# Slot products in three passes, key turns one slot later, stores during the scores, and two first loads in place of three

## The chip, the cores and the metric

The program runs on the eight cores of one Trainium2 chip. Each core runs the same instructions on its own share of the tokens, and no core waits for another. A core has TensorE (PE) for matrix products, VectorE (DVE), ScalarE (ACT) and GpSimd (POOL) for elementwise work, and SyncE (SP), which here issues nearly all DMAs. The engines run side by side and wait for one another on semaphores. The time is that of the slowest core in microseconds (us) on the device.

## What is computed

One step of a one-layer streaming encoder: a prompt of 1024 tokens and eight streams of 16 new tokens with caches, model width 1024.

```python
h = x + W_out( concat[ SWA-GQA-with-sinks(n1 x) , DiffAttn(n1 x) ] )
h = h + CrossAttn(n2 h, memory K/V)      # 4 heads over 256 memory tokens
h = h + W_down( relu(W_up n3 h)^2 )
y = final_rmsnorm(h)
# DiffAttn: softmax(q1 k1) - lam * softmax(q2 k2), a frame reads all chunks up to its own
# rmsnorm(x, g) = x * rsqrt(mean(x*x) + eps) * g
```

The layer also returns the keys and values that it made (`diff_k`, `diff_v`, `swa_k`, `swa_v`, `mem_k`, `mem_v`). Everything is in float32.

## The kernel before

**Tiling.** Each core owns 128 prompt tokens and 16 tokens of one stream, 144 columns together (`OWN`), in `h`, as eight tiles of 128 features. For its attention it needs keys and values of the other seven groups of 128 tokens as well; it computes them itself. These seven groups are the "slots" 1 to 7.

**Units.** All weights are cut into 61 units of 1024 x 256 (1 MB), loaded in order into ten buffers `w_raw`. Units 0 and 1 give the keys of the differential heads (`U_KB`), 2 the windowed keys and values (`U_KVA`), 3 to 6 the queries, 7 and 8 the values (`U_VB`), 9 to 12 the memory keys, then output, cross-attention and the MLP. A step `own t` is the product of one half unit with the core's own tokens in plain float32.

**Products of the slots** are made from halves: a factor is split into a part in a shorter float format, `x_hi` (or `w_hi`, `both_hi`), by ACT, and the rest, `x_lo` (`w_lo`, `both_lo`), by DVE or by DVE and POOL. A product is then hi x hi + hi x lo + lo x hi, with eight steps k over the features for each of the three. The step `slot u n` multiplies slot n with unit u. For slots 1 and 2 and units 0 and 1 a step stands alone (`split_products`): eight steps k of each kind, one kind after another. For slots 3 to 7 the units 0 and 1, and for all slots the units 7 and 8, are taken together with 512 columns, and the loop over k does the three kinds in turn:

```python
for k in range(KD):
    weights(u, k)
    weights(u + 1, k)
    mm(out, hi[:, k, :], both_hi[:, :, k, :], k == 0, False)
    of_first = mm(out, hi[:, k, :], both_lo[:, :, k, :], False, False)
    last = mm(out, lo[:, k, :], both_hi[:, :, k, :], False, k == KD - 1)
```

`x_slot n` makes `x_hi` and `x_lo` of slot n; `x_sum n` its norm. `slot_out u n` turns the product into rotated keys: DVE writes `slot_a` (line 1505) and twice `slot_b` (1511), POOL adds them to `slot_k` (1735). `kt u n` is the turn of these keys by PE (line 847, a product with the identity `ident`), which ACT copies into `kt`. `perm u` and `vt u` are small products for the own keys and values. All the small products (`kt`, `perm`, `vt`, `so`, `rb`, the later turns) share the PSUM banks 4 and 5, one after the other, and a bank is free only when ACT or DVE has read it.

**Order.** `schedule()` writes one list of steps out by hand. `big` adds a large product and lets the steps that were put off by `later(delay, ...)` in when so many large products have passed; `add` adds a step at once. `with_splits()` puts the loads and splits (`hi`, `lo`) of the units in between by a rough clock. Every engine walks this one list and does its own part of each step, so a step's place in it is its place on each engine's queue, and an engine that waits holds up everything behind it.

**The start.** SP issues `x_own` in two halves into `h`, then the head of `table` (norm weights `gains` and `ident`, 84 KB), then unit 0 in four parts (`w_first`), slot 1, unit 1, slot 2, the rest of the table, and so on. PE runs 16 products with ones to warm up and then `own 0`.

**The stores** of keys and values (`store kv`) stand behind the scores of the stream's differential heads (`E_SDIFF`), after the last slot. ACT may split unit 11 only when all eight stores have landed, as its `w_hi` lies over `v`; SP loads the memory caches behind the same count. In ACT's queue behind that split stand the copy of `o_small` (product `AVs`), the squares `o_sq` and two further splits; then `root` (POOL) and the scaling of `o_rows` and `o_small` (DVE), which the turn `To` on PE takes.

## Time and profile before

| | |
|---|---|
| three runs | 414.04, 434.14, 434.75 us (median 434.14) |
| profiled execution | 414.81 us, span of the slowest core 413.0 us |
| spans of the eight cores | 408.0 to 413.0 us |
| busy: PE, DVE, ACT, POOL | 398.8, 138.4, 127.4, 59.5 us |
| moved by DMA | 81.85 MB, mean 198 GB/s |
| chain that ended last | PE 94% |

The span runs from a core's first instruction to its last; the time has what lies around it too. Busy time says how long an engine had an instruction at work, not that it worked at its best. In the rows below a time is in us from the start of the span, and what stands in square brackets at the end of a timeline row is how long the engine stood idle before it and who released it. L843 is the line of the matrix product in a helper, L847 that of the turn, L1170 that of ACT's copy, so such rows are told apart by their tiles.

### The profile page before, as it was taken

The page shows a single profiled execution, that of the slowest core. Times are in us where ns is not written, and L with a number is a line of the kernel's source. Part 1 is how long each engine was busy: PE and PEld are TensorE (multiplying, and loading weights), DVE is VectorE, ACT ScalarE, POOL GpSimd, SP SyncE. Part 2 cuts the span into 40 slices and gives each one's busy share as a digit, 9 for nine tenths or more (in the row PEclk, how much of TensorE's full clock was granted, in tenths as well). Part 3 has the DMA queues.
Part 4 walks back from the last instruction along what each step waited for, and adds up shares of the span by engine and source line. Part 5 has one row for each costly group of instructions (what it writes and reads, how often), then busy time and mean ns, then how long its engine had stood idle before and what let it go on. Part 6 is the DMA issues. An engine that isn't in the chain of part 4 may idle for free.

```text
span 413.0 us, 8185 instructions; the slowest of 8 cores (408.0 to 413.0 us)
## 1 busy us (share of the span) xinstructions
PE 398.8 (97%) x3037; PEld 373.0 (90%) x3037; DVE 138.4 (34%) x322; ACT 127.4 (31%) x299; POOL 59.5 (14%) x89
## 2 busy tenths in 40 slices
PE   7998999999999999998999999999999999999994
PEld 7997978999777788888999999999999999999993
DVE  3866652378354504744316312012111110000002
ACT  4724550174345425650435013231111112101100
POOL 0051242232000002251314100021000000000000
PEclk9998999999999999999999999999999999999998
DMA  7999355463003366999787732599998888880001
GB/s 223 315 361 311 101 124 179 122 186 103 2 0 103 103 194 168 257 324 321 249 236 235 269 103 102 188 283 332 347 334 313 272 289 248 270 287 17 0 2 57
DMA packets 16182, 81.85 MB, mean 198 GB/s; under 512 B 2736, under 2 KB 4544, under 8 KB 7696
## 3 DMA queue, kind: packets, MB, share of 16 engines
q1 hardware_dynamic: 15856, 81.04, 62.2%
q8 instruction: 25, 0.41, 0.4%
q10 hardware_dynamic: 288, 0.30, 0.2%
q14 instruction: 13, 0.11, 0.1%
HBM read 79.73 MB, written 1.70 MB: 197 GB/s over the span
## 4 chain that ended last, share of the span: by engine, by line
PE 94%; DMA 1%; ACT 1%; issue 1%; DVE 1%; POOL 0%; SPq 0%; DVEq 0%; ACTq 0%; POOLq 0%
PE banks L843 90%; PE banks L847 3%; DMA w_raw<-in_w_first 1%; ACT w_hi L1170 1%; ACT o_sq L1353 0%; DVE y L1662 0%; POOL root L1693 0%; DVE rstd L1657 0%; SPq L765 0%; POOL slot_k L1735 0%; DVE slot_b L1511 0%; DVE slot_a L1505 0%; SPq L766 0%; ACT rope_b L1202 0%; ACT o_small L1170 0%
## 5 line engine op out<-in xcount | busy, mean ns | idle before, releaser
L843 PE MATMUL banks<-act_a,w_raw 128*128 128x144 f32 x928 | 116.4, 286 | 0.5 <-DMA w_raw<-in_w_first 0.5
L843 PEld LDWEIGHTS banks<-act_a,w_raw 128*128 128x128 f32 x928 | 114.9, 190 | 1.0 <-issue 0.6
L843 PE MATMUL banks<-hidden,w_raw 128*128 128x144 f32 x512 | 63.0, 286 | 0.0
L843 PEld LDWEIGHTS banks<-hidden,w_raw 128*128 128x128 f32 x512 | 62.9, 190 | 0.0
L843 PE MATMUL banks<-both_hi,x_hi 128*128 128x512 f32 (+1 forms) x128 | 44.0, 379 | 0.1
L843 PE MATMUL banks<-both_hi,x_lo 128*128 128x512 f32 (+1 forms) x128 | 42.7, 369 | 0.0
L843 PE MATMUL banks<-both_lo,x_hi 128*128 128x512 f32 (+1 forms) x128 | 42.6, 369 | 0.0
L843 PE MATMUL banks<-act_b,w_raw 128*128 128x144 f32 x256 | 31.7, 286 | 0.0
L1704 POOL TENSOR_TENSOR w_lo<-w_raw,w_hi 128x256 fp32r<-128x256 f32 x16 | 19.0, 1193 | 87.2 <-ACT w_hi L1170 87.2
L843 PEld LDWEIGHTS banks<-act_b,w_raw 128*128 128x128 f32 x256 | 31.5, 190 | 0.0
L843 PEld LDWEIGHTS banks<-both_hi,x_hi 128*128 128x128 f32 x128 | 22.6, 191 | 4.6 <-issue 0.8
L1252 ACT ACTIVATE hidden<-hidden 128x144 f32<-128x144 f32 x32 | 10.0, 321 | 53.6 <-DVE hidden L1403 53.6
L1446 DVE TENSOR_TENSOR w_lo<-w_raw,w_hi 128x768 fp32r<-128x768 f32 x16 | 17.1, 1081 | 28.0 <-ACT w_hi L1170 28.0
L843 PEld LDWEIGHTS banks<-both_hi,x_lo 128*128 128x128 f32 x128 | 22.6, 192 | 4.1
L843 PEld LDWEIGHTS banks<-both_lo,x_hi 128*128 128x128 f32 x128 | 22.5, 191 | 3.6
L1403 DVE SCALAR_TENSOR_TENSOR hidden<-banks,rstd 128x144 f32<-128x144 f32 x32 | 9.6, 307 | 46.3 <-PE banks L843 46.1
L1170 ACT ACTIVATE w_hi<-w_raw 128x1024 fp32r<-128x1024 f32 x16 | 16.0, 1048 | 21.2 <-DMA w_raw<-in_w 12.8
L1182 ACT ACTIVATE projected<-h 128x144 f32<-128x144 f32 x23 | 7.2, 311 | 49.3 <-DVE h L1461 49.3
L1461 DVE TENSOR_TENSOR h<-banks,h 128x144 f32<-128x144 f32 x7 | 2.2, 308 | 52.7 <-PE banks L843 52.7
L843 PE MATMUL banks<-xm_hi,w_hi 128*128 128x256 f32 x64 | 18.6, 290 | 0.6 <-POOL w_lo L1704 0.5
L843 PE MATMUL banks<-w_hi,xm_hi 128*128 128x256 f32 x64 | 18.7, 293 | 0.0
L1551 DVE TENSOR_REDUCE negmax<-banks 128x1 f32<-128x1024 f32 (+2 forms) x10 | 10.5, 1087 | 24.2 <-PE banks L843 24.2
(217 smaller groups left out, 532.4 us busy)
## 6 DMA issues: line engine op xcount, KB each, us to landing
w_raw<-in_w SPq DMA_DIRECT2D x60, 1024.0 KB, 7.1
x_raw<-in_x_slots SPq DMA_DIRECT2D x7, 512.0 KB, 10.0
x_rows<-in_x_rows SPq DMA_DIRECT2D x7, 512.0 KB, 8.9
w_raw<-in_w_first SPq DMA_DIRECT2D x4, 256.0 KB, 5.9
ck_diff<-in_ck_diff SPq DMA_DIRECT2D x1, 1024.0 KB, 5.7
xm_raw<-in_mem SPq DMA_DIRECT2D x1, 1024.0 KB, 5.7
cv_diff<-in_cv_diff SPq DMA_DIRECT2D x1, 1024.0 KB, 5.6
mem_rows<-in_mem_rows SPq DMA_DIRECT2D x1, 1024.0 KB, 5.5
```

Of the source, the lines that this page charges most:

```text
L843: return nc.tensor.matmul(out, lhs, rhs, start=start, stop=stop, skip_group_check=True)
L847: return nc.tensor.transpose(out, src, ident[0:n, 0:n])
L1170: return nc.scalar.activation(out, src, ACT.Copy, **kw)
L1182: nc.scalar.activation(projected[:, i % 4, :], src, ACT.Square).then_inc(s_hsq, 1)
L1252: nc.scalar.activation(hidden[:, x[2], :], hidden[:, x[2], :], ACT.Square).then_inc(s_hid, 1)
L1403: V.scalar_tensor_tensor(hidden[:, t, :], bank(("st", "up", t))[:, 0:OWN], 0.0, rstd, ALU.max, ALU.mult)\
L1446: last = V.tensor_tensor(lo[:, ks], raw[:, ks], hi[:, ks], ALU.subtract)
L1461: V.tensor_tensor(h[:, t, :], ps, h[:, t, :], ALU.add).then_inc(s_dve_free, 1)
L1551: V.tensor_reduce(negmax[:, k, 0:1], s[:, 0:w], AX.X, ALU.max, negate=True)\
L1704: G.tensor_tensor(w_lo(u)[:, ks], w_raw[RAW[u][0]][:, ks], w_hi(u)[:, ks].bitcast(F32), ALU.subtract).then_inc(s_wlo_pool, 1)
```

## The change

Four things are changed; what is computed stays as it was.

1. Products of slots that take two units together run in three passes over k: all hi x hi, then all hi x lo, then all lo x hi. The wait for `x_lo` stands ahead of the third pass, and the waits for the halves of the weights ahead of the matmul that reads them.
2. The turns `kt 0 2` and `kt 1 2` come behind slot 3 and those of slot 4 behind slot 5; `slot_out 0 2` comes ahead of `x_slot 3`.
3. `store kv` comes behind slot 2 of the values, during the scores of the own tokens.
4. Norm weights, own tokens and identity lie in one tile `own_in`, loaded in two DMAs; the third is gone. Slot 1 is loaded in two halves and split in two copies, and the first pass of `slot 0 1` waits for the second copy only at k = 4.

```diff
-        later(1, "kt", u, n)
+        later(2 if (u, n) == (0, 2) else 1, "kt", u, n)
...
-            later(2 if n == 3 else 1 if n < SLOTS else 2 + u, "kt", u, n)
+            later(2 if n in (3, 4) else 1 if n < SLOTS else 2 + u, "kt", u, n)
...
     slot_out(1, 1)
+    slot_out(0, 2)
     add("x_slot", 3)
-    slot_out(0, 2)
     slot(1, 2)
...
-    then = {3: [("load", "ck_diff")], 4: [("load", "mem")], 5: [("load", "cv_diff")],
+    then = {2: [("store", "kv")], 3: [("load", "ck_diff")], 4: [("load", "mem")], 5: [("load", "cv_diff")],
...
-    scores(E_SDIFF); add("mem_in", 0); add("mem_in", 1); add("store", "kv")
+    scores(E_SDIFF); add("mem_in", 0); add("mem_in", 1)
...
+OWN_PARTS = (0, 5 * KD + KD * OWN // 2, 5 * KD + KD * OWN + P)
...
-        h = sb("h", [P, KD, OWN])
+        own_in = sb("h", [P, 5 * KD + KD * OWN + P])
+        gains = own_in[:, 0:5 * KD].rearrange("p (g k) -> p g k", g=5)
+        h = own_in[:, 5 * KD:5 * KD + KD * OWN].rearrange("p (k t) -> p k t", k=KD)
+        ident = own_in[:, 5 * KD + KD * OWN:]
...
+                    if n == 1:
+                        for half in range(2):
+                            ks = slice(4 * half, 4 * half + 4)
+                            sp.dma_start(x_raw[:, 0, ks], a["x_slots"][0][:, ks]).then_inc((s_xslot[0], s_xslot_rest)[half], 16)
+                        return
...
-                            ks = slice(n * KD // X_PARTS, (n + 1) * KD // X_PARTS)
-                            sp.dma_start(h[:, ks, :], a["x_own"][:, ks, :]).then_inc(s_xown[n], 16)
-                        sp.dma_start(table[:, 0:TABLE_HEAD], a["table"][:, 0:TABLE_HEAD]).then_inc(s_gain, 16)
+                            cs = slice(OWN_PARTS[n], OWN_PARTS[n + 1])
+                            sp.dma_start(own_in[:, cs], a["x_own"][:, cs]).then_inc(s_xown[n], 16)
...
-                        sp.dma_start(table[:, TABLE_HEAD:], a["table"][:, TABLE_HEAD:]).then_inc(s_table, 16)
+                        sp.dma_start(table, a["table"]).then_inc(s_table, 16)
...
-                    pe.wait_ge(s_xhi, n)
                     for k in range(KD):
+                        if n == 1 and k == 0:
+                            pe.wait_ge(s_xhi_first, 1)
+                        elif k == (4 if n == 1 else 0):
+                            pe.wait_ge(s_xhi, n)
...
-                        if not alone:
+                        if u == U_KVA:
                             once(("slot", n), s_xlo, n)
                         hi, lo = x_hi[:, n - 1], x_lo[:, n - 1]
                         if x in TOGETHER_WITH:
+                            once(("x_hi", n), s_xhi, n)
                             for k in range(KD):
-                                weights(u, k)
-                                weights(u + 1, k)
+                                once(("hi", u, k // 4), s_whi, HALF_HI["hi", u, k // 4] + 1)
+                                once(("hi", u + 1, k // 4), s_whi, HALF_HI["hi", u + 1, k // 4] + 1)
                                 mm(out, hi[:, k, :], both_hi[:, :, k, :], k == 0, False)
+                            for k in range(KD):
+                                once(("lo", u, k // 4), s_wlo, HALF_LO["lo", u, k // 4] + 1)
+                                once(("lo", u + 1, k // 4), s_wlo, HALF_LO["lo", u + 1, k // 4] + 1)
                                 of_first = mm(out, hi[:, k, :], both_lo[:, :, k, :], False, False)
+                            of_first.then_inc(s_product, 1)
+                            once(("slot", n), s_xlo, n)
+                            for k in range(KD):
                                 last = mm(out, lo[:, k, :], both_hi[:, :, k, :], False, k == KD - 1)
-                            of_first.then_inc(s_product, 1)
...
-                        once("ident", s_gain, 16)
+                        once("ident", s_xown[X_PARTS - 1], 16)
...
-                        copy(x_hi[:, n - 1], x_raw[:, n - 1]).then_inc(s_xhi, 1)
+                        if n == 1:
+                            copy(x_hi[:, 0, 0:4], x_raw[:, 0, 0:4]).then_inc(s_xhi_first, 1)
+                            act.wait_ge(s_xslot_rest, 16)
+                            copy(x_hi[:, 0, 4:], x_raw[:, 0, 4:]).then_inc(s_xhi, 1)
+                        else:
+                            copy(x_hi[:, n - 1], x_raw[:, n - 1]).then_inc(s_xhi, 1)
...
-                            if n == 0:
-                                dve.wait_ge(s_gain, 16)
```

On PE, from `slot 1 2` on (rows with 256 columns are slots 1 and 2, with 512 slot 3; `slot_k` rows are the key turns, two for each step). Before:

```order
L843 MATMUL banks<-both_hi,x_hi 128x256 x8
L843 MATMUL banks<-both_lo,x_hi 128x256 x8
L843 MATMUL banks<-both_hi,x_lo 128x256 x8
L847 MATMUL banks<-table,slot_k 128x128 x4
L843 MATMUL banks<-both_hi,x_hi 128x512
L843 MATMUL banks<-both_lo,x_hi 128x512
L843 MATMUL banks<-both_hi,x_lo 128x512
```

The last three rows come eight times, and then the turn `kt 1 2`. After:

```order
L850 MATMUL banks<-both_hi,x_hi 128x256 x8
L850 MATMUL banks<-both_lo,x_hi 128x256 x8
L850 MATMUL banks<-both_hi,x_lo 128x256 x8
L854 MATMUL banks<-h,slot_k 128x128 x2
L850 MATMUL banks<-both_hi,x_hi 128x512 x8
L850 MATMUL banks<-both_lo,x_hi 128x512 x8
L850 MATMUL banks<-both_hi,x_lo 128x512 x8
L854 MATMUL banks<-h,slot_k 128x128 x4
L850 MATMUL banks<-act_a,w_raw_118 128x144 x16
L854 MATMUL banks<-h,slot_k 128x128 x4
```

The turn of `kt 1 1` alone stands ahead of slot 3 now, the four of slot 2 behind it, and the three kinds of products stand in blocks of eight. (In the changed kernel the identity is a part of the tile named `h`.)

On DVE at the same place, from `slot_out 1 1` on. Before:

```order
L1505 SCALAR_TENSOR_TENSOR slot_a<-banks,rstd_slot,slot_rope 128x256
L1511 SCALAR_TENSOR_TENSOR slot_b<-banks,rstd_slot,slot_rope 128x4x32 x2
L1451 TENSOR_TENSOR x_lo<-x_raw,x_hi 128x1024
L1505 SCALAR_TENSOR_TENSOR slot_a<-banks,rstd_slot,slot_rope 128x256
L1511 SCALAR_TENSOR_TENSOR slot_b<-banks,rstd_slot,slot_rope 128x4x32 x2
L1505 SCALAR_TENSOR_TENSOR slot_a<-banks,rstd_slot,slot_rope 128x256
L1511 SCALAR_TENSOR_TENSOR slot_b<-banks,rstd_slot,slot_rope 128x4x32 x2
```

After:

```order
L1523 SCALAR_TENSOR_TENSOR slot_a<-banks,rstd_slot,slot_rope 128x256
L1529 SCALAR_TENSOR_TENSOR slot_b<-banks,rstd_slot,slot_rope 128x4x32 x2
L1523 SCALAR_TENSOR_TENSOR slot_a<-banks,rstd_slot,slot_rope 128x256
L1529 SCALAR_TENSOR_TENSOR slot_b<-banks,rstd_slot,slot_rope 128x4x32 x2
L1469 TENSOR_TENSOR x_lo<-x_raw,x_hi 128x1024
L1523 SCALAR_TENSOR_TENSOR slot_a<-banks,rstd_slot,slot_rope 128x256
L1529 SCALAR_TENSOR_TENSOR slot_b<-banks,rstd_slot,slot_rope 128x4x32 x2
```

The second pair `slot_a`, `slot_b`, which is `slot_out 0 2`, has moved ahead of `x_lo` of slot 3.

On PE from `perm 2` (the first row) on. Before, the turns of slot 4 and the start of slot 5 (`vt 2` behind it is the rows of 128 and 16 rows of `projected`):

```order
L843 MATMUL banks<-projected,table 128x144
L847 MATMUL banks<-table,slot_k 128x128 x4
L843 MATMUL banks<-both_hi,x_hi 128x512
L843 MATMUL banks<-both_lo,x_hi 128x512
L843 MATMUL banks<-both_hi,x_lo 128x512
```

From the last matmul of slot 5 to the first of slot 6, before:

```order
L843 MATMUL banks<-both_hi,x_lo 128x512
L847 MATMUL banks<-table,projected 128x128
L847 MATMUL banks<-table,projected 16x128
L847 MATMUL banks<-table,slot_k 128x128
L843 MATMUL banks<-both_hi,x_hi 128x512
```

All four turns of slot 4 stood ahead of slot 5. After, the whole stretch:

```order
L850 MATMUL banks<-projected,table 128x144
L850 MATMUL banks<-both_hi,x_hi 128x512 x8
L850 MATMUL banks<-both_lo,x_hi 128x512 x8
L850 MATMUL banks<-both_hi,x_lo 128x512 x8
L854 MATMUL banks<-h,projected 128x128
L854 MATMUL banks<-h,projected 16x128
L854 MATMUL banks<-h,slot_k 128x128 x5
L850 MATMUL banks<-both_hi,x_hi 128x512 x8
```

Slot 5 stands right behind `perm 2`, and five turns stand behind `vt 2` where one stood.

On SP the stores stood behind the loads of units 11 to 13. Before:

```order
L746 DMA w_raw_119<-in_w 128x2048
L746 DMA w_raw_116<-in_w 128x2048
L746 DMA w_raw_117<-in_w 128x2048
L753 DMA out_diff_k<-kt 512x1x144
L753 DMA out_swa_k<-ka 128x144
L753 DMA out_diff_v<-v 128x512
L753 DMA out_diff_v_new<-v_new 16x512
L753 DMA out_swa_v<-va 128x128
L753 DMA out_swa_v_new<-va_new 16x128
L753 DMA out_swa_old_k<-in_swa_rows_k 16x896
L753 DMA out_swa_old_v<-in_swa_rows_v 16x896
L746 DMA w_raw_121<-in_w 128x2048
```

After, they stand ahead of the load of the stream's cached keys, `ck_diff`:

```order
L749 DMA w_raw_125<-in_w 128x2048
L761 DMA out_diff_k<-kt 512x1x144
L761 DMA out_swa_k<-ka 128x144
L761 DMA out_diff_v<-v 128x512
L761 DMA out_diff_v_new<-v_new 16x512
L761 DMA out_swa_v<-va 128x128
L761 DMA out_swa_v_new<-va_new 16x128
L761 DMA out_swa_old_k<-in_swa_rows_k 16x896
L761 DMA out_swa_old_v<-in_swa_rows_v 16x896
L805 DMA ck_diff<-in_ck_diff 128x2048
```

The eight stores are the same and in the same order; the loads of units 14 and 15 now follow those of 11 to 13 directly.

## Rows read from the trace of the kernel before

**Rows 1.** Cores view: us from first to last instruction, mean granted clock.
```profile
core 0: 408.0 us, clock 0.999
...
core 4: 413.0 us, clock 0.991
core 5: 412.6 us, clock 0.998
```

**Rows 2.** The page: busy us (share) xinstructions; granted clock by fortieths, in tenths.
```profile
PE 398.8 (97%) x3037; PEld 373.0 (90%) x3037; DVE 138.4 (34%) x322; ACT 127.4 (31%) x299; POOL 59.5 (14%) x89
...
PEclk9998999999999999999999999999999999999998
```

**Rows 3.** Timeline 173 to 190 us, core 4: start, us, what, idle before.
```profile
175.49 0.48 PE L843 MATMUL banks<-va_new,t_small 16*128 16x128 f32 x2
...
178.11 1.06 ACT L1170 ACTIVATE w_hi<-w_raw 128x1024 fp32r<-128x1024 f32 x1 [4.81 <-DMA out_swa_old_v<-in_swa_rows_v]
...
187.90 0.63 PE L847 MATMUL banks<-table,o_rows 128*128 128x128 f32 x4 [2.38 <-DVE o_small L1610]
```

**Rows 4.** Timeline 27 to 36 us, core 4, of DVE, POOL and PE.
```profile
28.92 1.76 DVE L1451 TENSOR_TENSOR x_lo<-x_raw,x_hi 128x1024 fp32r<-128x1024 f32 x1 [0.20 <-ACT x_hi L1170]
...
31.74 0.72 POOL L1735 TENSOR_TENSOR slot_k<-slot_a,slot_b 128x256 f32<-128x256 f32 x1 [2.13 <-DVE slot_b L1511]
...
32.60 0.41 PE L847 MATMUL banks<-table,slot_k 128*128 128x128 f32 x2 [2.13 <-POOL slot_k L1735]
```

**Rows 5.** Waits of PE on core 4: who waited for whom, us, times, longest.
```profile
PE banks L847 <- DVE rope_b L1487: 0.5, 1, 0.5
PE banks L843 <- POOL w_lo L1704: 0.5, 1, 0.5
PE banks L843 <- DMA w_raw<-in_w_first: 0.5, 1, 0.5
```

**Rows 6.** Windows, core 4: busy us of PE, PEld, DVE, ACT, POOL; clock, DMA, GB/s.
```profile
32.60:40.20 7.60, 7.60 (x28) 6.10 (x29) 3.75 (x11) 3.31 (x5) 1.28 (x2) 0.78 0.99 323
100.00:120.00 20.00, 20.00 (x115) 14.82 (x114) 10.00 (x17) 8.24 (x23) 0.00 (x0) 1.00 0.08 26
```

**Rows 7.** Waits of PE on core 5.
```profile
PE banks L847 <- DVE o_small L1610: 2.4, 1, 2.4
PE banks L847 <- POOL slot_k L1735: 2.1, 1, 2.1
...
PE banks L843 <- DMA w_raw<-in_w_first: 1.5, 1, 1.5
PE banks L843 <- ACT x_hi L1170: 1.0, 1, 1.0
```

**Rows 8.** Chain that ended last, core 4: start, us, what (24 matmuls of slot 5).
```profile
54.49 5.55 PE banks L843 x24
```

**Rows 9.** Timeline 59 to 62 us, core 4: `vt 2`, `kt 2 1`, second copy of `vt 2`.
```profile
59.88 0.38 PE L847 MATMUL banks<-table,projected 128*128 128x128 f32 x2
...
60.10 0.27 PE L847 MATMUL banks<-table,slot_k 128*128 128x128 f32 x1
...
60.53 0.25 ACT L1170 ACTIVATE va_new<-banks 16x128 f32<-16x128 f32 x1
```

**Rows 10.** SP's issues, 1 to 4.3 us, core 4: start, us, line, what.
```profile
1.96 0.43 SPq L766 DMA_DIRECT2D table<-in_table  x1
2.43 1.85 SPq L769 DMA_DIRECT2D w_raw<-in_w_first  x4
```

**Rows 11.** The page: costliest groups, xcount | busy us, mean ns of one.
```profile
L1170 ACT ACTIVATE w_hi<-w_raw 128x1024 fp32r<-128x1024 f32 x16 | 16.0, 1048 | 21.2 <-DMA w_raw<-in_w 12.8
```

**Rows 12.** DMA views of the first loads, core 4: KB each, median us to landing.
```profile
w_raw<-in_w_first SPq DMA_DIRECT2D x1, 256.0 KB, 5.7
...
w_raw<-in_w_first SPq DMA_DIRECT2D x4, 256.0 KB, 5.9
h<-in_x_own SPq DMA_DIRECT2D x2, 288.0 KB, 3.5
```

More of the change, by code:

```diff
@@ L481 @@
 TABLE, TABLE_WIDTH = {}, 0
-TABLE_HEAD = 5 * KD + P
-for _name, _w in (("gains", 5 * KD), ("ident", P), ("perm", P), ("own_rope", 2 * OWN), ("pick", P), ("side", 2),
+OWN_PARTS = (0, 5 * KD + KD * OWN // 2, 5 * KD + KD * OWN + P)
+for _name, _w in (("perm", P), ("own_rope", 2 * OWN), ("pick", P), ("side", 2),
                   ("subln", 1), ("sink_row", 1)):
@@ L563, in columns @@
             return table[:, at:at + w]
-        ident, perm, pick, side = columns("ident"), columns("perm"), columns("pick"), columns("side")
+        perm, pick, side = columns("perm"), columns("pick"), columns("side")
         subln, sink_row = columns("subln"), columns("sink_row")
         own_rope = columns("own_rope").rearrange("p (s t) -> p s t", s=2)
-        gains = columns("gains").rearrange("p (g k) -> p g k", g=5)
         vector = sb("vector", [P, 8 + 4 * HD])
@@ L650, in build @@
         s_rows = [sem(f"s_rows{n}") for n in range(SLOTS + 3)]
+        s_xslot_rest, s_xhi_first = sem("s_xslot_rest"), sem("s_xhi_first")
         s_xsq, s_summed_own = sem("s_xsq"), sem("s_summed_own")
@@ L1605, in _ @@
                         if name == "own":
-                            dve.wait_ge(s_gain, 16)
+                            dve.wait_ge(s_xown[X_PARTS - 1], 16)
                         dve.wait_ge(s_root, ROOT[x] + 1)
@@ L1834 @@
             "table": np.concatenate([c[n].reshape(P, -1) for n in TABLE], axis=1),
-            "x_own": columns(np.concatenate([tiles[0], g["x_sample"][i]])),
+            "x_own": np.concatenate([gains.reshape(P, -1), columns(np.concatenate([tiles[0], g["x_sample"][i]])).reshape(P, -1),
+                                     c["ident"]], axis=1),
             "x_rows": np.stack(tiles),
```

5 lines of the change are left out of this document (2 added, 3 removed).

## The prediction

> **What bounds the kernel now.** I read the cores view first: the eight cores end between 408.0 us (core 0) and 413.0 us (core 4), and the time is that of the slowest [rows 1]. The page then says who works: PE (TensorE) is busy for 398.8 of 413.0 us, 97% [rows 2]. So nothing is gained except where PE stands still or runs at the lower clock, and waits of other engines count only where they end in one of PE's. Those stalls are few. On core 4 they are 2.38 us on `o_small` [rows 3], 2.13 on `slot_k` [rows 4], and three of about 0.5 on `rope_b`, `w_lo` and the first unit `w_raw` [rows 5]. One loss stands in no list of waits: the page's row of the clock has one slice below 9 in the middle, the fourth, and the windows give 0.78 as the mean clock from 32.60 to 40.20, right behind the stall on `slot_k` [rows 2, 6]. PE was at work there at 2.4 GHz for a part and at 1.2 GHz for the rest, so (1 - 0.78) x 7.60 = 1.7 us went.
>
> The late cores are late for different reasons. Core 5 ends at 412.6 with a clock of 0.998, so it has no such dip [rows 1]; it pays `o_small` 2.4, `slot_k` 2.1, the first unit 1.5 and `x_hi` 1.0 [rows 7]. The change must help each late core.
>
> **The sum is made against** the profiled execution: span 413.0, time 414.81, so 1.8 us lie outside the span. The three runs shown are 414.04, 434.14 and 434.75: the profiled one stands beside the lowest, and their median, 434.14, lies 4.7% above it; nothing in the trace accounts for that.
>
> **Part 1, key turns behind the next slot, and three passes.** PE stands from 30.47 to 32.60 because `kt 0 2` comes right behind `kt 1 1` and its input is late: VectorE (DVE) does `x_lo` of slot 3 first, 28.92 to 30.68, then the rotation `slot_out`, 1.06 us, and GpSimd's `slot_k` starts at 31.74 and takes 0.72 [rows 4]. The change puts `slot_out 0 2` ahead of that `x_lo` and both turns of pair 2 behind the 24 wide matmuls of slot 3, which take 5.5 us at full clock [rows 8]. What PE meets first is now slot 3. Its `x_hi` is there, since the `x_lo` made from it began at 28.92. Its `x_lo` is 1.06 later, at 31.74. In the old order over k PE wants `x_lo` with the third matmul, at about 31; with three passes it wants it two thirds in, at 30.5 + 3.7 = 34.2. So the three passes are worth 2.4 us of margin here, and without them part of the stall would only change its name. The late inputs come next: `slot_k 0 2` is ready at 28.92 + 1.06 + 0.72 = 30.7 and `slot_k 1 2` at 31.74 + 1.06 + 0.72 = 33.5, both ahead of 36, when they are wanted. Gain: 2.1 us on cores 4 and 5, and on core 4 the 1.7 of the clock too, as it follows that stall and the row of the clock shows no second place. Matmuls and weight loads are 3037 each [rows 2]: no weight was kept between two matmuls before, so the new order over k costs no load.
>
> **Part 2, the turns of pair 4.** They leave their place behind `perm 2`, where PE waited 0.5 us for a bank [rows 5], and stand behind slot 5 and `vt 2`. Here banks decide again. Only banks 4 and 5 serve the small products: `vt 2` takes 5, `kt 0 4` takes 4, `kt 1 4` takes 5 and must wait until ScalarE (ACT) has copied `vt 2` out, and `kt 2 1` waits for the copy of `kt 0 4`. Before, `vt 2` started at 59.88 and took PE 0.22 us, and its second copy ended at 60.78, 0.9 us after that start [rows 9]. PE has two such turns to do in this time, 0.44 us, so it stands for about 0.5, and some 0.1 more for the next copy. Bounds: 0.2, if ACT is quicker to start; 0.9, if nothing overlaps. I take 0.6, the row's own figure. Against 0.5 removed this part costs 0.1 us.
>
> **Part 3, the stores of keys and values.** Before, ACT wanted to split a weight unit and waited 4.81 us for the last store to land [rows 3]; behind that split on ACT's queue stand the copy of `o_small`, the squares, two more splits, and then `root` on GpSimd and the scaling on DVE, for which PE waits 2.38 us at 187.90. What the copy needs, the product `AVs`, ended on PE at 175.97. So without the stores the copy starts at about 176.1 in place of 179.1, where the split of 1.06 us ended: the whole chain moves 3.0 us forward. PE got to its turn at 185.52; 0.5 earlier without the `w_lo` stall on the same chain. It then wants at 185.0 what is ready at 187.9 - 3.0 = 184.9. Both stalls go: 2.4 + 0.5 = 2.9 on core 4 and 2.4 on core 5. Core 0 ends 5.0 us ahead of core 4, which is what the clock, this chain and the start make up there (1.7 + 2.9 + 0.45), so I give it none of the three. Bounds: 1.5, if only half of the chain moves, and 2.9. The stores land where the DMA engines have a share of 0.08, between 100 and 120 [rows 6], so they push nothing away. On SP they are eight issues ahead of `ck_diff`, whose data nobody reads before the last slot is done; what they wait for, the rotations and `vt 8`, is over by then.
>
> **Part 4, the start.** Norm weights and identity ride in the two `x_own` loads; the load between them and `w_first` is gone, and SP issues `w_first` at 1.96 in place of 2.43 [rows 10]. The bytes ahead are the same. So the first unit lands 0.47 earlier if issue decides, not at all if bytes alone do, and up to the full 1.5 of core 5 if the 84 KB load with its short rows held up the queue. I take 0.45 on both cores. `x_slot 1` comes in halves and is copied in halves. A copy of 1024 columns takes 1.05 [rows 11], so half of it about 0.6; all of `x_hi` is ready 0.45 earlier, and four matmuls of the first pass (0.5 us) run before the second half is wanted. Of core 5's wait of 1.0 I take off 0.75; the bounds are 0 and 1.0.
>
> Here a rule speaks against the change. The four parts of `w_first`, 256 KB each like the new halves, left 0.46 us apart; the first landed 5.7 us after its issue, and the median of the four is 5.9 [rows 12]: a further part cost its bytes and nothing fixed. The Trainium skill (DMA: Bandwidth & Descriptors, Anatomy of one DMA) counts a fixed 2.0 us for each DMA besides its bytes, measured there on DMAs that GpSimd issues; by it, as an estimate from that page, the second half would land about 2 us later than the whole did, and the sum would be 1 to 2 us higher. I go by the row.
>
> **Sum** (span, then parts 1, clock, 2, 3, 4):
> core 4: 413.0 - 2.1 - 1.7 + 0.1 - 2.9 - 0.45 = 405.95.
> core 5: 412.6 - 2.1 - 0 + 0.1 - 2.4 - 1.2 = 407.0.
> core 0: 408.0 - 2.1 - 0 + 0.1 - 0 - 0 = 406.0.
> They lie within 1.1 us of one another, from 5.0 apart before, which is what one expects if the stalls were the whole difference. The slowest is 407.0; with 1.8 outside the span that is 408.8 us, 1.4% below 414.81.
>
> **Rivals.** (a) A new wait takes some of it back: the banks of part 2 at 0.9, the start worth nothing on core 5 (1.2), or half clock once more behind the new stall (1.7). For it: a dip has followed a stall on core 4. Against it: none followed there after 2.38 us at 185.5, nor after 0.5 us [rows 2], nor on core 5 after 2.1. One or two of these give 410 to 411.5. (b) Each half of `x_slot 1` pays a latency of its own. The nearest row is the `x_own` loads, 3.5 us for 288 KB on a queue just started [rows 12]; if the second half came that much behind the first, PE would stand up to 3.5 - 0.5 = 3.0 us at the fifth matmul of slot 1, and core 5 would end at 410.8: 412.6 in all. The page cited above points this way. (c) Faster by over 2%, below 406.5: core 0 alone ends at 406.0 + 1.8 = 407.8, so every core would have to gain over 1 us at the start. (d) Slower than before: PE now works almost without a gap from 8 to 406 us on eight cores at once, and the granted clock falls for a stretch. Each us at half clock costs 0.5, so this decides from (414.8 - 408.8) / 0.5 = 12 us on the slowest core; a mean of 0.78 over 40 us would give 408.8 + 8.8 = 417.6. Against it: the row of the clock shows no fall from 190 to 400, where PE already has no gap. (e) The stall only moves: PE waits at slot 3 for `x_lo`, or reaches unit 2 too soon. `x_lo` has 2.4 us; a miss of 1 us gives 409.8.
>
> **Numbers.** The forecast has 0.70, (a) and (e) together 0.14, (b) 0.04, (c) 0.08, (d) 0.04. The forecast's own range by the bounds of the parts is 407 to 411. With (a) and (c) it is 406 to 411.5. These hold for an execution like the profiled one. If the time is given as the median of runs like the three shown, of which two lay at 434, the same change reads 434.14 x 408.8 / 414.81 = 427.8; I hold that for over 2 in 10, so the range reaches it: 406 to 429. About 2% is what a measurement of this kernel can tell from no change; 2% below 414.81 is 406.5. Beyond it lies (c), and a little of the forecast where the execution before it falls long: faster 0.11. Slower by over 2% (above 423) is the harder half of (d): 0.03. Same: 0.86.
>
> **What would show it.** Right: PE goes from the turn of `kt 1 1` into slot 3 without a wait, at a clock of 1.00; a wait of 0.4 to 0.7 behind `vt 2` on ACT; ACT waits for no store near 173, PE not for `o_small`; `w_first` is issued at about 1.96; the spans of the cores lie within 1.5 us. Wrong: a wait of PE for `x_lo` in slot 3, for `x_hi` at the fifth matmul of slot 1 or for a weight load behind 165 us, or a clock under 1.00 in the middle of the span.

## The result, and the profile after

| | before | after |
|---|---|---|
| undisturbed runs, first set | 414.04, 415.11, 416.24 us | 408.66, 408.82, 410.67, 411.62 us |
| ratio | | 0.9877, 95% interval 0.9845 to 0.9909 |
| profiled execution: time, slowest span | 414.81, 413.0 us | 408.82, 407.1 us |
| spans of its cores | 408.0 to 413.0 | 406.2 to 407.1 |
| all six runs, median | 425.19 us | 411.14 us |

The change is a gain of 1.2%: clear of no change, and under 2%. The forecast was 408.8 us for an execution like the profiled one, and the profiled one has 408.82; but two of the four runs lie 2 to 3 us above it. Cores whose mean granted clock is below 0.98, as it is for some or all of them in many executions, are left out of every figure below, the others, and runs that have only others, are called undisturbed, and "the mean over the cores" is the mean over the spans of all undisturbed cores in all executions of a kernel.

The cores view of after, which answers to [rows 1]:

```profile
core 0: 406.7 us, clock 0.999
...
core 4: 406.3 us, clock 0.996
core 5: 407.1 us, clock 0.995
```

The page of after: busy time, and the granted clock in fortieths of the span [rows 2].

```profile
PE 397.4 (98%) x3037; PEld 372.1 (91%) x3037; DVE 137.5 (34%) x322; ACT 128.5 (32%) x300; POOL 60.5 (15%) x89
...
PEclk9999999999999999999999999999999999999998
```

The slice at 8 is gone. The windows of core 4 show it at the place of the old stall [rows 6]:

```profile
30.00:33.00 3.00, 3.00 (x17) 2.50 (x16) 2.79 (x12) 2.52 (x5) 2.00 (x2) 1.00 1.07 345
33.00:40.00 7.00, 7.00 (x49) 6.48 (x48) 4.76 (x13) 4.62 (x11) 2.85 (x3) 1.00 0.99 332
```

PE is busy for all of it, at a clock of 1.00. The timeline of core 4 there, which answers to [rows 4]:

```profile
29.44 1.22 DVE L1469 TENSOR_TENSOR x_lo<-x_raw,x_hi 128x1024 fp32r<-128x1024 f32 x1
29.67 1.58 POOL L1753 TENSOR_TENSOR slot_k<-slot_a,slot_b 128x256 f32<-128x256 f32 x1 [0.15 <-DVE slot_b L1529]
30.00 0.38 PE L854 MATMUL banks<-h,slot_k 128*128 128x128 f32 x2
30.14 2.09 PE L850 MATMUL banks<-both_hi,x_hi 128*128 128x512 f32 x8
...
35.70 0.60 PE L854 MATMUL banks<-h,slot_k 128*128 128x128 f32 x4
```

Slot 3 (the row of 30.14) follows the turn of `kt 1 1` without a gap, and the four turns of pair 2 come at 35.70. `x_lo` ends at 30.66 and `slot_k 0 2` at 31.25, both long before they are read. The waits of PE on core 4, complete [rows 5]:

```profile
PE banks L850 <- POOL singles L1705: 1.8, 1, 1.8
PE banks L854 <- ACT va_new L1186: 0.6, 1, 0.6
PE banks L850 <- ACT projected L1198: 0.3, 1, 0.3
```

And on core 5, which now ends last [rows 7]:

```profile
PE banks L850 <- DMA w_raw<-in_w_first: 0.7, 1, 0.7
PE banks L854 <- ACT va_new L1186: 0.6, 1, 0.6
PE banks L850 <- ACT projected L1198: 0.3, 1, 0.3
PE banks L850 <- DVE diag L1633: 0.3, 1, 0.3
PE banks L854 <- DVE o_small L1628: 0.2, 1, 0.2
```

`singles` is the time before PE starts at all and was there before. `slot_k` 2.1 and core 4's `w_lo` are gone, and of `o_small` 2.4 there is 0.2 left on core 5; `va_new` is the bank behind `vt 2`; `diag`, an input of the small product behind `slot 0 1`, is new. The start in core 5's timeline and in its DMA view [rows 10, 12]:

```profile
1.97 1.84 SPq L776 DMA_DIRECT2D w_raw<-in_w_first  x4
...
9.83 3.18 PE L850 MATMUL banks<-act_a,w_raw 128*128 128x144 f32 x24 [0.69 <-DMA w_raw<-in_w_first]
12.26 0.61 ACT L1186 ACTIVATE x_hi<-x_raw 128x512 fp32r<-128x512 f32 x1
13.05 0.63 ACT L1186 ACTIVATE x_hi<-x_raw 128x512 fp32r<-128x512 f32 x1 [0.17 <-DMA x_raw<-in_x_slots]
```
```profile
w_raw<-in_w_first SPq DMA_DIRECT2D x4, 256.0 KB, 7.5
...
h<-in_x_own SPq DMA_DIRECT2D x1, 352.0 KB, 5.1
```

SP issues `w_first` 0.46 us earlier, as said, but on this core it takes 7.5 us from issue to landing, where it took 7.0 before (on core 4 it is 5.9 both times); the second half of `x_own`, now 352 KB, takes 5.1.

### The profile page after: what moved, and what is told of

It reads as the page before. It is cut to its first block, busy times and chain, and to the rows that moved or that the text cites. A ratio compares the mean times of both kernels' runs of the same rounds, so it can differ in the third digit from the quotient of the medians.

```text
span 407.1 us, 8194 instructions; the slowest of 8 cores (406.2 to 407.1 us)
## 1 busy us (share of the span) xinstructions
PE 397.4 (98%) x3037; PEld 372.1 (91%) x3037; DVE 137.5 (34%) x322; ACT 128.5 (32%) x300; POOL 60.5 (15%) x89
## 4 chain that ended last, share of the span: by engine, by line
PE 92%; DVE 2%; DMA 2%; ACT 2%; issue 1%; POOL 0%; SPq 0%; DVEq 0%; ACTq 0%; POOLq 0%
PE banks L850 89%; PE banks L854 3%; DMA w_raw<-in_w_first 2%; DVE both_lo L1460 1%; ACT w_hi L1186 1%; POOL root L1711 0%; ACT o_sq L1373 0%; DVE x_lo L1469 0%; DVE y L1680 0%; DVE rstd L1675 0%; SPq L773 0%; ACT both_hi L1186 0%; SPq L776 0%; ACT o_small L1186 0%; ACT rope_b L1218 0%
## 5 line engine op out<-in xcount | busy, mean ns | idle before, releaser
L850 PE MATMUL banks<-both_hi,x_hi 128*128 128x512 f32 (+1 forms) x128 | 30.2, 376 | 0.0
L850 PE MATMUL banks<-both_hi,x_lo 128*128 128x512 f32 (+1 forms) x128 | 28.2, 363 | 0.0
L850 PE MATMUL banks<-both_lo,x_hi 128*128 128x512 f32 (+1 forms) x128 | 28.2, 363 | 0.0
L850 PEld LDWEIGHTS banks<-both_hi,x_hi 128*128 128x128 f32 x128 | 21.3, 188 | 4.3 <-issue 1.0
L1765 POOL TENSOR_TENSOR rope_a<-projected 128x144 f32<-128x144 f32 x3 | 1.5, 487 | 121.0 <-ACT projected L1198 121.0
## 6 DMA issues: line engine op xcount, KB each, us to landing
x_rows<-in_x_rows SPq DMA_DIRECT2D x7, 512.0 KB, 11.7
```

What stands on the lines that cost most here:

```text
L850: return nc.tensor.matmul(out, lhs, rhs, start=start, stop=stop, skip_group_check=True)
L1765: G.tensor_tensor(square_sum, projected[:, (i - 1) % 4, :] if t == 1 else square_sum, projected[:, i % 4, :], ALU.add).then_inc(s_sqsum, 1)
```

## The experiments

Each kernel is after with one thing changed unless another is named. "Low clock" counts the cores at a mean granted clock of 0.980 to 0.994. The error is one standard error of the mean, with every core counted as a draw of its own.

| kernel | cores | mean span, us | against after | low clock |
|---|---|---|---|---|
| before | 372 | 410.54 +- 0.08 | +3.68 | 52% |
| after | 128 | 406.86 +- 0.09 | | 8% |
| turns of pair 2 back | 30 | 409.97 +- 0.17 | +3.11 | 50% |
| only PE's half of that back | 20 | 407.96 +- 0.08 | +1.10 | 5% |
| only DVE's half of that back | 32 | 407.20 +- 0.20 | +0.34 | 13% |
| one loop over k back | 58 | 407.44 +- 0.11 | +0.58 | 3% |
| stores back | 56 | 407.34 +- 0.17 | +0.48 | 4% |
| start back | 44 | 407.13 +- 0.08 | +0.27 | 0% |
| only the halves of slot 1 back | 24 | 406.88 +- 0.13 | +0.02 | 0% |
| before, with turns of pair 2 moved | 44 | 408.16 +- 0.23 | +1.30 | 14% |
| `w_first` issued by ACT | 102 | 410.08 +- 0.12 | +3.22 | 63% |
| turns spread out | 36 | 406.08 +- 0.14 | -0.78 | 3% |
| the same and `so` earlier | 18 | 405.95 +- 0.25 | -0.91 | 6% |
| 20 rounds of warm products | 46 | 406.92 +- 0.10 | +0.06 | 9% |

The rows come from several chips, and the mean of before alone lies between 410.2 and 410.8 on four of them. A few tenths between two rows can therefore be the chip's. Taken against before on the same chip, after gains 3.67 (its second set), start back 3.48 +- 0.16, halves back 3.29 +- 0.27, stores back 3.26 +- 0.22, one loop back 3.16 +- 0.18 and turns back 0.63: the turns stand clear of this, the start and the halves do not.

**After once more**, to see whether its two late executions recur.

> The kernel after, unchanged, beside the others of this set. Three of its 40 core spans at undisturbed clock so far lie at 409 to 410.5 with a clock of 0.992 to 0.993, the rest at 405.6 to 407.7. Theory A (a dip of the clock strikes about one core in 14 by chance, and eight cores make it half of the executions): one or two of five executions at 410 to 412, mean over the cores 406.9, time 408.6 to 409 otherwise. Rival B (those executions had another cause that does not recur): all at 408.5 to 409.2.

Theory A, with one run above its range: four undisturbed runs, two at 408.68 and two at 411.69 and 413.48 us, where cores 6 and 7 or 5 and 6 end at 409.3 to 411.8 at clocks of 0.990 to 0.994. In the two late runs of the first set it was core 4. Ratio 0.9909, 0.984 to 0.9978.

**Turns of pair 2 back.**

```diff
-        later(2 if (u, n) == (0, 2) else 1, "kt", u, n)
+        later(1, "kt", u, n)
...
-    slot_out(0, 2)
     add("x_slot", 3)
+    slot_out(0, 2)
```

> The kernel after with the key turns of pair 2 and slot_out 0 2 at their old places, the three passes kept. Theory A: PE stands 2.1 us for slot_k between the turns of pair 1 and slot 3 on every core, and on some cores the granted clock falls behind it, worth up to 1.7 us: slowest span 409.2 with no dip, 410.9 with one. Rival B (the three passes carry the gain, as slot 3 no longer wants x_lo early): under 0.5 us of wait, 407.1 to 407.6. Rival C (the stall is there, but the dip came from something else, for instance the late cores of before): 2.1 us on every core and a clock of 1.00 behind it, 409.2.

Theory A. All four undisturbed cores of the profile have the wait of 2.1 us for `slot_k`, and two of them the dip. Windows, core 0 and then core 2, with PE alone: length, busy us, granted clock, DMA share, GB/s.

```profile
33.00:36.00 3.00, 2.29 (x7) 0.64 1.04 371
36.00:40.50 4.50, 4.50 (x18) 0.86 0.93 299
```
```profile
33.00:36.00 3.00, 2.99 (x14) 1.00 1.03 354
36.00:40.50 4.50, 4.50 (x28) 1.00 1.01 360
```

These cores end at 411.5 and 409.1 us. The same stall costs the clock on one core and not on the other; half of the cores of this kernel have a low clock, as in before, against 8% in after. So this part alone is worth 3.1 us for the mean core: 2.1 of stall, and on half of the cores the clock (those with a low clock end 1.3 us later on the mean than the others, 410.6 against 409.3). That makes 2.1 + 0.65; the last 0.4 is not accounted for.

**Its two halves apart.** Once only the turn is put back (first hunk above), once only `slot_out` (second hunk).

> The kernel after with the turn kt 0 2 back ahead of slot 3, slot_out 0 2 still ahead of x_lo. In the trace of after slot_k 0 2 is done at 31.25 us on core 4 (GpSimd takes 1.58 us beside x_lo, not 0.74) and PE is past the turn of kt 1 1 at 30.2. Theory A (the move on DVE alone leaves half of the stall): PE waits 1.0 us for slot_k on every core, and as 1 us is well under 2.1 the clock does not fall: cores 407.6 to 408.0 on the mean (406.9 + 1.0). Rival B (by the prediction's times, slot_k at 30.7 against 30.5): a wait of 0.2, mean 407.0. Rival C (any stall here costs the clock): waits of 1.0 and a clock under 0.995 on a third or more of the cores, mean 408.3 to 408.8.

> The kernel after with slot_out 0 2 back behind x_lo of slot 3 and the turns of pair 2 still behind slot 3. Theory A (the move on PE is enough: slot_k 0 2 is ready by 32 and wanted at 35.7): no wait anywhere, mean over the cores 406.8 to 407.0, as after. Rival B (DVE's order matters for what follows): a wait of 0.3 us or more for slot_k 1 2 or for rstd behind slot 3, mean 407.2 or more.

With the turn back, core 4's timeline has

```profile
31.58 0.41 PE L854 MATMUL banks<-h,slot_k 128*128 128x128 f32 x2 [1.01 <-POOL slot_k L1753]
```

1.0 us, and one core in 20 with a low clock, no more than in after: theory A. With `slot_out` back no new wait appears on the two undisturbed cores of the profile, which is A, but the mean moves by 0.34, 1.5 errors, to B's lower bound of 407.2: A is likely, 0.3 us can't be excluded. The move on PE is what counts; DVE's order alone left half of the stall.

**One loop over k back** (the products that take two units).

> The kernel after with the old loop over k for the products that take two units (the three kinds in turn). Theory A: x_lo of slot 3 is ready at 30.7 us and slot 3 starts at 31.0 to 31.3, so the third matmul finds it there: no wait over 0.3 us and a slowest span of 407.1 to 407.4; the passes are worth nothing in this order. Rival B (the passes carry the 2.4 us of margin that the prediction gave them): PE waits 0.5 to 1.5 us at the third matmul of slot 3 or for a w_lo, span 407.6 to 408.6.

In between. Every core has one new wait; on core 4:

```profile
30.94 0.47 PE L850 MATMUL banks<-both_hi,x_hi 128*128 128x512 f32 x1 [0.42 <-DVE x_lo L1463]
```

It stands ahead of slot 3's first matmul and not its third, since the old code waits for `x_lo` ahead of the whole step. 0.42 of stall, +0.58 +- 0.14 of span. Rival B's lower end is nearer than A.

**Stores back** behind the scores of the stream's heads.

```diff
-    then = {2: [("store", "kv")], 3: [("load", "ck_diff")], ...
+    then = {3: [("load", "ck_diff")], ...
-    scores(E_SDIFF); add("mem_in", 0); add("mem_in", 1)
+    scores(E_SDIFF); add("mem_in", 0); add("mem_in", 1); add("store", "kv")
```

> The kernel after with the stores of keys and values back behind the scores of the stream's heads. Theory A (each part's price is the stall it removed): the last store lands late again, and on the cores where it lands latest PE waits 2.4 us for o_small and 0.5 for w_lo, as on cores 4 and 5 of before; on the others 0 to 1.2. Slowest span 407.1 + 2.4 to 2.9, 409.5 to 410.0. Rival B (the landing of the stores is set by the DMA engines and does not move with PE): PE now comes 2 to 4 us earlier to the same place, so it waits that much longer, 4 to 6 us, and the slowest span is 411 to 413. Rival C (the stores were not the cause, o_small was only late on cores that were late anyway): no wait over 0.5, span 407 to 407.5.

The mechanism is A's, the size below it. The wait is back on two cores of eight, 1.6 us on core 2 and on core 3

```profile
PE banks L854 <- DVE o_small L1628: 1.9, 1, 1.9
```

and they end last, at 408.2 and 408.3. B falls: the wait is no longer than before. The mean core loses 0.5; the latest tenth of the cores begins at 409.2, against 407.8 in after. Ratio to before 0.9914 (0.9878 to 0.9949).

**Start back**, the whole fourth part of the change undone; and **only the halves of slot 1 back** (one load, one copy):

```diff
-                    if n == 1:
-                        for half in range(2):
-                            ks = slice(4 * half, 4 * half + 4)
-                            sp.dma_start(x_raw[:, 0, ks], ...)
-                        return
                     sp.dma_start(x_raw[:, n - 1], a["x_slots"][n - 1]).then_inc(s_xslot[n - 1], 16)
```

> The kernel after with the start of before: x_own in two loads, the head of the table in a third, slot 1 in one load and one copy. Theory A (the start is set by bytes, and behind them by DVE's chain to the turn rb): the mean over the cores of the time at which own 2 starts moves by 0.2 to 0.6 us, and the slowest span is 407.4 to 408.2. Rival B (the prediction's terms): w_first lands 0.45 later and x_hi 0.75 later, 1.2 us on the core with the late start, 408.3. Rival C (halves cost latency of their own): the old start is not slower on any core, 406.5 to 407.1.

> The kernel after with slot 1 in one load and one copy again, the start in two x_own loads kept. Theory A (the halves give a little: x_hi is wanted when w_first is through): PE waits 0.3 to 1.0 us for x_hi on most cores in place of 0 to 0.7, mean over the cores 407.0 to 407.3. Rival B (the prediction's term): 0.75 us on each late core, mean 407.5, slowest 407.9. Rival C (by the rule that each further DMA costs 2 us): the whole load is better, mean 406.0 to 406.5.

Start: +0.27 +- 0.12 on the spans. In the profiles `own 2`, the large product behind `slot 0 1`, begins at 17.01 us on the mean of the eight cores before, at 16.47 after and at 17.20 with the start back: 0.73 later, just above A's 0.2 to 0.6. The slowest span of the profile is 408.0, in A's range of 407.4 to 408.2, but B's 408.3 stands right beside it. Halves: +0.02 +- 0.16, below A's range; by the comparison on its own chip it is 0.4 +- 0.3, at A's upper end. C is excluded, B's mean of 407.5 not quite. PE does wait for `x_hi` without the halves, 0.8 to 1.3 us on the four undisturbed cores, on core 4

```profile
PE banks L845 <- ACT x_hi L1178: 1.3, 1, 1.3
```

but then no core of these waits for `diag`, which three of eight do in after: PE waits in one place or in the other, since behind slot 1 stands a chain over DVE and GpSimd that the halves don't shorten.

**Before, with the turns of pair 2 moved** and nothing else.

> The kernel before with the key turns of pair 2 and slot_out 0 2 moved, and nothing else: one loop over k, old turns of pair 4, old stores, old start. Theory A (the turns carry the gain: 2.1 us of stall on every core and the dip behind it on half of them, less 0.4 for x_lo of slot 3, which the one loop wants early): the mean over the cores falls from 410.6 to about 408.0, the slowest to 409.5 to 411, where stores and start still bite. Rival B (the stall only changes its name, as the prediction held for the one loop over k): PE waits 1 us or more for x_lo in slot 3, mean 409 to 409.5, slowest 411 to 412.

Theory A: mean 408.16, that is 2.4 us gained, and 0.4 for `x_lo` on every core. Core 2 also showed the dip at another place: it waited 2.4 us for `o_small`, and behind it the windows give

```profile
180.00:184.00 4.00, 2.11 (x18) 1.00 0.99 315
184.00:188.00 4.00, 3.50 (x20) 0.67 1.04 342
188.00:192.00 4.00, 4.00 (x33) 0.90 0.95 283
```

so it ended at 411.0. Core 3, with 2.2 us there, kept a clock of 1.00.

**`w_first` issued by ACT** at the very start, beside SP's `x_own`, to better the start.

```diff
+                        for n in range(FIRST_PARTS):
+                            nc.scalar.dma_start(w_raw[FIRST_RAW[0]][:, ks, :], a["w_first"][n]...)
```

> The kernel after with the four parts of w_first issued by ScalarE at the very start, beside SyncE's x_own, where SyncE issued them at 1.97 to 3.4 us. Theory A (the first unit lands when issue lets it, and the engines have room early): w_first lands 0.5 to 0.9 us earlier, own 0 has no wait, mean span 406.2 to 406.5 and less spread between the cores. Rival B (bytes decide): the last part lands within 0.2 us of where it did, spans as before. Rival C: x_own is pushed back by what runs beside it, own 0 begins later, spans 0.3 to 0.5 longer.

A and B missed, and C has a part of the mechanism but not the size: the second half of `x_own` took 5.8 to 7.3 us to land (5.1 on core 5 of after), but `own 0` began no later on core 2 (7.26). The unit landed later and the kernel is slower than after by 3.2 us (ratio to before 0.9972). Core 2's timeline, DMA view and windows (busy us of PE, PEld, DVE, ACT, POOL; clock, DMA, GB/s):

```profile
1.06 1.98 ACTq L1240 DMA_DIRECT2D w_raw<-in_w_first  x4
...
1.96 1.00 SPq L756 DMA_DIRECT2D x_raw<-in_x_slots  x2
3.01 0.54 SPq L749 DMA_DIRECT2D w_raw<-in_w  x1
...
15.05 1.49 PE L846 MATMUL banks<-act_a,w_raw 128*128 128x144 f32 x8 [3.01 <-DMA w_raw<-in_w_first]
```
```profile
x_raw<-in_x_slots SPq DMA_DIRECT2D x2, 256.0 KB, 8.6
```
```profile
12.00:15.00 3.00, 0.04 (x1) 0.00 (x0) 1.17 (x3) 0.00 (x1) 0.00 (x0) 1.00 0.96 301
...
16.00:20.00 4.00, 4.00 (x23) 4.00 (x22) 3.03 (x7) 4.00 (x10) 0.71 (x1) 0.59 0.94 294
```

Issued 0.9 us earlier, the last part came at 15.0. Slot 1, unit 1 and slot 2, on SP's queue, no longer stand behind it. The halves of slot 1, issued after `w_first` from 1.96 to 2.96, needed 8.6 us on the median, so they were there by about 11.5, well ahead of that last part. The Trainium skill (DMA: Bandwidth & Descriptors, Queues, rings and completion order) says that each DMA engine takes turns among the queues that have work; this landing of later data first agrees. Over the eight cores PE's last wait for `w_first` ended between 11.7 and 15.0 us; in the two profiles of after none ended past 10.6. And behind the stall of 3.0 us the clock is 0.59 from 16 to 20.

**Turns spread out**, so that at most two steps of turns lie between two products; then with `so` (which DVE's `var` follows) ahead of `x_slot 1` as well.

```diff
-        later(2 if (u, n) == (0, 2) else 1, "kt", u, n)
+        later(2 if (u, n) in ((0, 2), (U_KVA, 1)) else 1, "kt", u, n)
...
-            later(2 if n in (3, 4) else 1 if n < SLOTS else 2 + u, "kt", u, n)
+            later(2 if n == 3 else 1 + u if n < SLOTS else 2 + u, "kt", u, n)
```

> The kernel after with the key turns spread out so that never more than two lie between two products (kt 0 4 behind slot 1 of unit 2, kt 1 4 behind slot 5, kt 2 1 and kt 0 5 behind slot 6, and so on). Theory A (the 0.6 us behind vt 2 is a wait for a bank and nothing else): the wait of 0.6 for va_new is gone on every core and no other takes its place; core spans fall by 0.5 to 0.6, the mean from 406.9 to 406.3. Rival B (the wait moves to the next bunch of turns): a wait of 0.3 to 0.6 for a copy of kt elsewhere, spans as before it.

> The kernel after with the turns spread out (as in the run before it of that edit) and the step so, which DVE's var serves, ahead of x_slot 1, so that var, root and diag run before x_lo of slot 1. Theory A: besides the 0.6 us of va_new the 0.3 us of diag are gone on the cores that have it, and x_lo starts when x_hi allows, as before: mean over the cores 405.9 to 406.0, waits only for w_first, x_hi and projected. Rival B (the DVE has no gap ahead of x_lo): x_lo is late by 0.15 to 0.3 and PE waits for it in slot 1, mean 406.1 to 406.3.

Theory A for both. The waits of PE on core 2 of the first, but for `singles` all of them:

```profile
PE banks L850 <- ACT projected L1198: 0.3, 1, 0.3
PE banks L854 <- DVE o_small L1628: 0.2, 1, 0.2
PE banks L850 <- issue: 0.2, 1, 0.2
```

No core waits for `va_new` any more, and nothing stands in its place but 0.7 us for `slot_k` on core 4 (core 1 of after has 0.4 for it): -0.78 +- 0.17 (ratio to before 0.9865, 0.9773 to 0.9957). With `so` earlier `diag` is gone from every core of the profile too; its gain is too small to measure, so there the waits speak for A and the mean does not decide. Both versions beat before and after.

A last step loads the identity in a DMA of its own behind slot 1.

> The same with the identity (64 KB) taken out of x_own's second load and loaded behind slot 1. Theory A (bytes ahead of w_first decide when it lands): x_own's second part and w_first land 0.2 to 0.3 us earlier (64 KB at some 250 GB/s), mean over the cores 405.6 to 405.8. Rival B (what decides is a pause of the queues at 4 to 6 us, not bytes): mean 405.9 to 406.0, as without it.

Inconclusive: it has no figure in the table, nor has a second run of it. Its ratio to before was 0.9923 (0.9896 to 0.995), that of the version without it, beside it, 0.9899 (0.9872 to 0.9925): no gain to be seen.

**20 rounds of warm products** in place of 16, so that PE is at work until 8.0 to 9.5 us (7.1 to 8.3 in after) and what lands late finds it busy. Two earlier runs of it give no figure.

> The kernel after with 20 rounds of warm products instead of 16, a third time, as every core of the earlier runs ran at a low granted clock. Theory A (late cores come from the stall on w_first): no core between 409 and 412 with a clock of 0.990 to 0.994, mean over the cores 407.2 to 407.9. Rival B: about one core in 14 of that kind, as in after.

Open. In after 8 of 128 cores end above 408.5 us, up to 411.8, all of them at a clock of 0.990 to 0.994; here 2 of 46, up to 409.1, both at 0.996 or above. The four cores at 0.994 are not late ones (406.95 on the mean). The mean core loses nothing, where A had 0.3 to 1.0. Were the rate that of after, three of 46 would be expected. But with 16 rounds there is none either among the 44 cores with the start back and the 24 with the halves back, and the stall on `w_first` that A blames was seen without a fall of the clock. Core 6 of the kernel with the stores back, its wait and then its window:

```profile
PE banks L850 <- DMA w_raw<-in_w_first: 2.6, 1, 2.6
```
```profile
8.00:20.00 12.00, 10.17 (x81) 1.00 0.99 308
```

So it is with all six such waits of 1.8 to 2.6 us in the profiles of after and its variants with one queue. No profile shows one of the late executions of after itself, and where its clock falls stays open.

## Why the prediction was right or wrong

**Part 1** was right in place and size: no wait between `kt 1 1` and slot 3 on any core, clock 1.00 behind it, and 3.1 us on the mean core when it is undone. Right too: the loads of weights cost nothing more (PEld is busy for 372.1 us, 373.0 before). Two details were wrong. `slot_k 0 2` was to be ready at 30.7 and is at 31.25, as GpSimd takes 1.58 us for it beside `x_lo` and not 0.72. In this order that is free; with the turn left in place it made a wait of 1.0 us, where the prediction's times give 0.2. And `x_lo` was to be ready at 31.74 and is at 30.66, as DVE, which now starts it first, takes 1.22 us for it and not 1.76. So the three passes, given 2.4 us of margin, hardly needed it: without them 0.4 us of stall and 0.6 of span come back, and the stall stands ahead of the whole step, not at the third matmul as the prediction read the old order.

**The clock** was read too narrowly. "It follows that stall and the row of the clock shows no second place" holds for one execution of one core. The same trace already had the dip on cores 1, 2, 4, 6 and 7 (0.77 on the mean from 33 to 40.5 us on each) and not on cores 0, 3 and 5, behind the same 2.1 us. "None followed there after 2.38 us at 185.5" was taken as evidence that this place is safe; in another execution a dip followed 2.4 us at that very place, and with two queues others followed `w_first`. The same stall costs the clock in some executions and not in others.

**Part 2** was right to the figure: 0.6 us behind `vt 2` on all eight cores. Taking it away gave 0.78 +- 0.17.

**Part 3** was right: SP issues the stores from 93 to 109 us and no engine waits for them. The chain to the scaling of `o_small` came forward so far that PE waits 0.2 for it on cores 0, 2 and 5 and nothing on the others; the forecast had a margin of 0.1. That core 0 gains nothing was right as well.

**Part 4 is the step that failed, by its size.** "I take 0.45 on both cores" and "of core 5's wait of 1.0 I take off 0.75" made 1.2 us for core 5 and 0.45 for core 4. The step `own 2`, the large product behind `slot 0 1`, moved from 17.66 to 17.20 us on core 5 and from 16.38 to 16.30 on core 4: 0.46 and 0.08. On cores 0 and 2 it came 0.7 later, on the other four 0.6 to 1.9 earlier, 0.54 earlier on the mean of the eight. Undone, the start is worth 0.27 us on the mean span, and the halves 0.02. PE's rows on core 5, slot 1's first pass, the product with `diag` and `own 2`, before and after:

```profile
14.49 1.19 PE L843 MATMUL banks<-both_hi,x_hi 128*128 128x256 f32 x8 [1.02 <-ACT x_hi L1170]
17.42 0.41 PE L843 MATMUL banks<-diag,ones 128*128 128x144 f32 x2
17.66 2.61 PE L843 MATMUL banks<-act_a,w_raw 128*128 128x144 f32 x20
```
```profile
13.21 1.46 PE L850 MATMUL banks<-both_hi,x_hi 128*128 128x256 f32 x8
16.88 0.48 PE L850 MATMUL banks<-diag,ones 128*128 128x144 f32 x2 [0.28 <-DVE diag L1633]
17.20 2.98 PE L850 MATMUL banks<-act_a,w_raw 128*128 128x144 f32 x23
```

Slot 1 does start 1.28 us earlier there, as much as was forecast, but `own 2` only 0.46. Two terms were missing. Behind `x_hi` stands a chain from `x_lo` over `var` and `root` to `diag`, which PE waits for as soon as it no longer waits for `x_hi`; on core 5 `x_lo` starts at 14.05 in place of 14.34, behind the `both_lo` of the first unit, and the last piece of `diag` at 16.50 in place of 16.79, 0.29 earlier. And an earlier issue is not always an earlier landing: on core 5 PE is through `own 0` at 13.0, against 13.1 before, while on core 4 the wait for `w_first` of 0.5 is gone.

The misses of this part show at the end of the cores: core 4 ends 0.35 and core 0 0.7 us behind the forecast, where `own 2` fell short by 0.37 and came 0.67 late. That core 5 met its forecast of 407.0 with 407.1, and with it the time, is luck: the start gave it 0.74 too little, and its last output landed some 0.4 us sooner behind PE's last product, which the forecast had not.

The halves did not cost a latency each, rival (b): on core 5 ACT copied the first at 12.26 and waited 0.17 for the second, and the one wait of PE at the fifth matmul, on core 3, a sign of being wrong in the prediction, is 0.28 us. By the fixed 2.0 us for each DMA (the Trainium skill, DMA: Bandwidth & Descriptors, Anatomy of one DMA) the whole load would be the better one, by 1 to 2 us as an estimate from that page; measured, the halves are not the slower ones (0.02 +- 0.16). Where several DMAs are under way on SP's queue, the row was the better guide here. Of the other rivals, (c), (d) and (e) did not come: the gain is under 2%, the row of the clock shows no fall in the middle, and PE does not wait for `x_lo` in slot 3.

**The sum, and what it left out.** Core 4, core 5 and core 0 were to end at 405.95, 407.0 and 406.0; they end at 406.3, 407.1 and 406.7. But the time is that of the slowest of eight, and which core is late, and by how much, differs from execution to execution: `w_first` lands late on some (PE's wait for it ranges from 0 to 2.6 us over the profiles of after and its variants with one queue), and some have a low clock. The sum treated core 4 and core 5 of one execution as the late cores, and this is the second thing that it had wrong. With one late core in sixteen above 408.5, about four executions in ten have at least one (1 - 0.94^8 = 0.4), and those are the runs of 410.67 and 411.62. Core 4 of these has a clock of 0.992 and 0.993. So rival (a), given at most 0.14, fits two of the four, as "half clock once more"; behind which stall, and whether behind the one that (a) named, no run shows.

**The parts nearly add up**: 3.11 for the turns, 0.58 for the passes, 0.48 for the stores and 0.27 for the start, 4.4 in all against 3.7 between before and after. A likely reason for the excess is what two parts share: with the old turns PE stands ahead of slot 3 anyway and the passes have nothing to give; without them the sum is 3.9. The three small ones are each of the size that the chips differ by.

## What to carry to other kernels

Where PE is busy for 97% of the span, list its own stalls and ask of each whether the clock falls behind it: a stall of 2.1 us cost 2.1 us on one core and nearly twice as much on the next. When the time is that of the slowest of several cores, read the stalls of all of them, since a stall that depends on when a DMA lands moves from core to core, and the slowest of eight can be later than one profile tells. When a wait is taken away, look for the next input behind it: here PE exchanged `x_hi` for `diag`. Loads that something waits for first did best here on one queue, ahead of the rest: a second queue started them sooner and landed them later.

## What the runs showed of the hardware that was not expected

- The clock falls behind a stall in some executions and not in others, and no run shows what decides. Behind 2.1 us of `slot_k` it fell on five of eight cores in the profile of before and on two of four with the turns back; about half of the cores of these kernels have a low clock (52 and 50%), against 8% in after. Behind `w_first` on two queues it fell on four of eight cores, after last waits of 1.0, 2.1, 2.7 and 3.0 us; on one queue six waits of 1.8 to 2.6 us left it at 1.00. It then stands at 1.2 GHz for part of the time (0.64 and 0.86 on the mean from 33 to 40.5 us above), and comes back.
- GpSimd and DVE slow each other down: `slot_k` takes 0.72 us alone and 1.58 beside `x_lo`, and `x_lo` 1.22 when it starts first and 1.76 when it starts during a `slot_k`, as in before, where one ran from 28.86 to 29.60 [rows 4]. The Trainium skill (SBUF — State Buffer, Who interferes with whom) says that a DVE instruction with two inputs from SBUF and a GpSimd instruction that reads SBUF hold each other up, the first of them running through; the traces agree, as the one that starts first has its short time.
- Two queues for the first loads: the last part of `w_first` landed at 15.0 us on core 2, where PE on core 5 of after is through all products with that unit by 13.0 (9.83 + 3.18), though it was issued earlier.
